# Last two weight units of an output projection, multiplied tile by tile with the router's work between the products

### What does this kernel compute?

```python
def merge_branches(oa, ob, ga, gb, p):
    mix = sigmoid(ga) * (oa @ p['w_proj_a']) + sigmoid(gb) * (ob @ p['w_proj_b'])
    return mix @ p['w_out']                                   # (640, 1024) @ (1024, 1024)
...
    x = x + g1 * rms_norm(merge_branches(oa, ob, ga, gb, p), p['g_post_mix'])
    x = channel_sublayer(x, sh2, sc2, g2, p)
...
def channel_sublayer(x, sh, sc, gt, p):
    h = rms_norm(x, p['g_pre_ffn']) * (1 + sc) + sh
    return x + gt * rms_norm(hierarchical_moe(h, p), p['g_post_ffn'])
...
    lg = t @ p['w_router_group'] + p['b_router_group']        # 4 groups
    le = t @ p['w_router_expert'] + p['b_router_expert']      # 32 experts
```

### What does the change do?

Units 24 and 25 (the second column half) are no longer each multiplied with all tiles. TensorE takes unit 24 and then unit 25 of one tile, then the next tile. Between the two products of tile i (from tile 2 on) it transposes the scaled rows of tile i-2, and the router product of tile 0 stands after tile 3. ScalarE splits unit 25 right after unit 24 and interleaves its copies and squares; VectorE's order follows. GpSimd's code is not touched. Four weight loads that waited for unit 24 and for unit 25 now all wait for the last product, and the store of tile 0's rows is issued earlier. The column buffer `h2T` moves to another place, and ScalarE makes the last half copy that VectorE made.

```diff
-        h2T = at("h2T", D, offset=late_base)
+        h2T = own_slot[:, 0:D]
...
                 for x in range(HL):
-                    sp.wait_ge(tile_mm, 5 * (NS - HL + x + 1))
+                    sp.wait_ge(tile_mm, 5 * (NS - 2 if x == 0 else NS))
                     ring_load(RAW_MIX + 2 * x)
                     ring_load(RAW_MIX + 2 * x + 1)
                     if x == 0:
                         ring_load(9)
+                        store_h2(0)
...
             split_hi(24)
+            split_hi(25)
...
-            split_hi(25)
...
-            for i in range(NT):
-                merged_rows(1, i)
-                if 0 < i < NT - 1:
-                    x1_squares(i - 1)
...
+            merged_rows(1, 0)
+            x1_squares(0)
+            merged_rows(1, 1)
+            x1_squares(1)
+            merged_rows(1, 2)
             h2_columns(0)
-            x1_squares(NT - 2)
+            x1_squares(2)
+            merged_rows(1, 3)
             h2_columns(1)
             logit_rows(0)
             h2_columns(2)
-            x1_squares(NT - 1)
+            x1_squares(3)
+            merged_rows(1, 4)
             logit_rows(1)
             logit_rows(2)
+            x1_squares(NT - 1)
             h2_columns(3)
...
-            transpose_h2(0)
-            transpose_h2(1)
-            router(0)
-            transpose_h2(2)
+            for i in range(NT):
+                if i == 0:
+                    pe.wait_ge(lo_done, 25)
+                pe.wait_ge(y_cp, i + 1)
+                out_product(24, i)
+                if i >= 2:
+                    transpose_h2(i - 2)
+                if i == 0:
+                    pe.wait_ge(lo_done, 26)
+                out_product(25, i).then_inc(tile_mm, 2)
+                if i == 3:
+                    router(0)
             router(1)
             logits(0)
             router(2)
             logits(1)
+            logits(2)
             transpose_h2(3)
-            logits(2)
             transpose_h2(4)
...
-            merged_mean_square(0)
             for i in range(NT):
-                gated(1, i)
                 if i:
                     mean_square(i - 1)
+                merged_mean_square(i)
+                gated(1, i)
+                if 0 < i < NT - 1:
+                    scaled_h(i - 1)
                 new_x(i)
-                if i + 1 < NT:
-                    merged_mean_square(i + 1)
-                if i:
+                if i == NT - 1:
                     scaled_h(i - 1)
+                if 2 <= i < NT - 1:
+                    shifted_h(i - 2)
             mean_square(NT - 1)
-            shifted_h(0)
+            shifted_h(2)
             scaled_h(NT - 1)
```

More of the change, by code:

```diff
@@ L256, in build @@
         rows_ring = at("rows_ring", 10 * UNIT, offset=rows_ring_base)
-        h2T_v = [h2T[:, :], pt[:, 0:D]]
+        h2T_v = [h2T, pt[:, 0:D]]
         rlT = orow[0:NR, 0:2 * P]
@@ L484, in build @@
         h2_part = sem("h2_scaled")
-        h2t_v = sem("last_h2_half_copied_by_vector")
         g_in = [sem(f"gate_slot{i}_landed") for i in range(GATE_SLOTS)]
@@ L778, in all_experts, with store_h2 @@
                     ring_load(j)
+                def store_h2(i):
+                    sp.wait_ge(h2_done, i + 1)
+                    sp.dma_start(h2_d[i * P:(i + 1) * P, :], yr[:, i, :]).then_inc(h2_out, 16)
                 for x in range(HL):
-                    sp.wait_ge(tile_mm, 5 * (NS - HL + x + 1))
+                    sp.wait_ge(tile_mm, 5 * (NS - 2 if x == 0 else NS))
                     ring_load(RAW_MIX + 2 * x)
@@ L787, in all_experts @@
                 ring_load(11)
-                for i in range(NT):
-                    sp.wait_ge(h2_done, i + 1)
-                    sp.dma_start(h2_d[i * P:(i + 1) * P, :], yr[:, i, :]).then_inc(h2_out, 16)
+                for i in range(1, NT):
+                    store_h2(i)
                 sp.wait_ge(h2_part, NT)
@@ L1300, in _ @@
             split_hi(24)
+            split_hi(25)
             def merged_rows(n, i):
-                ac.wait_ge(tile_mm, 5 * (23 + 2 * n) + i + 1)
+                ac.wait_ge(tile_mm, 5 * 23 + i + 1 if n == 0 else 5 * 24 + 2 * (i + 1))
                 if n + i:
@@ L1315, in h2_columns @@
             def h2_columns(i):
-                for j in range(2 if i < NT - 1 else 1):
+                for j in range(2):
                     ac.wait_ge(h2t_done, 2 * i + j + 1)
@@ L1709, in _, with out_product @@
             transpose_mix(NT - 1)
[L1711 to L1728, removed]
+            def out_product(s, i):
+                u = s % 2
+                sl = slice(i * P, (i + 1) * P)
+                return product(bank(i), [(4 * u + kk, kk) for kk in range(4)], whi(s % HL), wlo(s % HL),
+                               lambda k: ah[:, k, sl], lambda k: al[:, k, sl], u == 0, u == 1)
+            for s in (22, 23):
+                pe.wait_ge(lo_done, s + 1)
+                for i in range(NT):
+                    if s == 22:
+                        pe.wait_ge(mh_done, 2 * i + 2)
+                        pe.wait_ge(ml_done, 2 * i + 2)
+                    out_product(s, i).then_inc(tile_mm, 1)
+                if s == 22:
+                    shift = modc[:, :].rearrange("p (j s) -> p j s", s=2)
+                    for k in range(KD):
+                        ins = pe.matmul(bank(7)[0:NR, 0:2], wr_v[:, k, :], shift[:, 24 + k, :], start=(k == 0), stop=(k == KD - 1))
+                    ins.then_inc(rt_mm, 1)
             def transpose_h2(i):
@@ L1742, in router @@
             def router(i):
-                pe.wait_ge(h2t_cp, min(2 * i + 2, 2 * NT - 1))
-                if i == NT - 1:
-                    pe.wait_ge(h2t_v, 1)
+                pe.wait_ge(h2t_cp, 2 * i + 2)
                 pe.wait_ge(rt_cp, i - 1) if i >= 2 else pe.wait_ge(y_cp, 8 + i)
@@ L2290, in shifted_h @@
                 ve.tensor_tensor(yr[:, i, :], yr[:, i, :], br_v[:, 4 + min(i, 1), :], ALU.add).then_inc(h2_done, 1)
-            merged_mean_square(0)
             for i in range(NT):
-                gated(1, i)
                 if i:
                     mean_square(i - 1)
+                merged_mean_square(i)
+                gated(1, i)
+                if 0 < i < NT - 1:
+                    scaled_h(i - 1)
                 new_x(i)
-                if i + 1 < NT:
-                    merged_mean_square(i + 1)
-                if i:
+                if i == NT - 1:
                     scaled_h(i - 1)
+                if 2 <= i < NT - 1:
+                    shifted_h(i - 2)
             mean_square(NT - 1)
-            shifted_h(0)
+            shifted_h(2)
             scaled_h(NT - 1)
[L2305 to L2310, removed]
+            shifted_h(3)
+            shifted_h(4)
             ve.wait_ge(rl_done, NT)
```

### What does the profiler show before the change?

One profiled execution on the slowest core, in us unless ns is written; L12 is line 12 of the kernel. 1 busy time (PEld: TensorE's weight loads), 2 busy tenths in 40 slices (PEclk: granted clock), 3 DMA queues, 4 the chain that ended last, 5 costly groups with the idle time before them and its releaser, 6 DMA issues. The chain is left out here.

```text
span 1118.3 us, 13849 instructions
## 1 busy us (share of the span) xinstructions
PE 1003.4 (90%) x5491; PEld 605.9 (54%) x5491; DVE 355.6 (32%) x634; ACT 281.4 (25%) x534; POOL 145.1 (13%) x226
## 2 busy tenths in 40 slices
PE   4999999999978899999994999997899998677976
PEld 2677778777757788787883333332233333222322
DVE  3553034111378887355176010000000000000007
ACT  4233314321367765112261010000000100000004
POOL 2122222000011210200031010000000010000002
PEclk9899999999989999899996999999899999888998
DMA  9734535454460031545276999999999999999994
GB/s 359 259 114 155 138 113 195 160 179 156 163 208 1 7 127 39 198 124 168 98 315 218 398 414 420 420 421 421 421 421 420 421 420 420 421 420 420 422 420 174
DMA packets 73334, 301.60 MB, mean 270 GB/s; under 512 B 8044, under 2 KB 14317, under 8 KB 48050
## 3 DMA queue, kind: packets, MB, share of 16 engines
q1 hardware_dynamic: 62064, 271.07, 61.5%
q0 software_dynamic: 11040, 29.54, 7.7%
q10 hardware_dynamic: 162, 0.05, 0.0%
HBM read 283.34 MB, written 25.33 MB: 276 GB/s over the span
## 5 line engine op out<-in xcount | busy, mean ns | idle before, releaser
L1439 PE MATMUL psum<-w_hi,act_hi 128*128 128x512 f32 (+1 forms) x480 | 188.6, 393 | 2.8 <-ACT rows L1224 1.4
L1441 PE MATMUL psum<-w_hi,act_lo 128*128 128x512 f32 (+1 forms) x480 | 184.0, 383 | 0.0
L1440 PE MATMUL psum<-w_lo,act_hi 128*128 128x512 f32 (+1 forms) x480 | 183.7, 383 | 0.0
L1836 PE MATMUL psum<-rows_ring,expert_x_columns 128*64 128x512 f32 (+1 forms) x488 | 118.0, 618 | 12.8 <-DMA rows_ring<-in_w_e 9.7
L1836 PE MATMUL psum<-weights_ring,expert_x_columns 128*64 128x512 f32 (+1 forms) x456 | 124.3, 621 | 5.4 <-DMA rows_ring<-in_w_e 4.7
L1370 ACT ACTIVATE expert_y<-psum 128x512 f32<-128x512 f32 x18 | 10.8, 597 | 421.0 <-PE psum L1847 421.0
L1439 PEld LDWEIGHTS psum<-w_hi,act_hi 128*128 128x128 f32 x480 | 90.9, 189 | 32.4 <-issue 14.2
L1441 PEld LDWEIGHTS psum<-w_hi,act_lo 128*128 128x128 f32 x480 | 90.8, 189 | 18.2
L1440 PEld LDWEIGHTS psum<-w_lo,act_hi 128*128 128x128 f32 x480 | 91.1, 190 | 16.2
L1970 DVE TENSOR_TENSOR w_lo<-raw_mix,w_hi 128x2048 fp32r<-128x2048 f32 (+1 forms) x24 | 52.9, 2202 | 146.3 <-ACT w_hi L1119 146.3
L1836 PE MATMUL psum<-raw_mix,expert_x_columns 128*64 128x512 f32 (+1 forms) x272 | 77.9, 636 | 4.3 <-DMA raw_mix<-in_w_e 1.9
(11 more groups left out here) (361 smaller groups left out, 1396.0 us busy)
## 6 DMA issues: line engine op xcount, KB each, us to landing
rows_ring<-in_w_e SPq DMA_DIRECT2D x71, 1024.0 KB, 27.6
weights_ring<-in_w_e SPq DMA_DIRECT2D x63, 1024.0 KB, 27.4
raw_mix<-in_w_e SPq DMA_DIRECT2D x36, 1024.0 KB, 26.7
raw_mix<-in_w_in SPq DMA_DIRECT2D x16, 1024.0 KB, 5.7
raw_mix<-in_w_ada SPq DMA_DIRECT2D x16, 1024.0 KB, 6.8
expert_slot_of_its_own<-in_w_e SPq DMA_DIRECT2D x11, 1024.0 KB, 28.6
pt<-in_w_e SPq DMA_DIRECT2D x11, 1024.0 KB
ada_first<-in_w_ada SPq DMA_DIRECT2D x8, 1024.0 KB, 12.9
```

The lines of the kernel that those rows point to most:

```text
L1439: pe.matmul(out, a_hi(ka_), w_hi[:, kw, :], start=s, stop=False)
L1440: pe.matmul(out, a_hi(ka_), w_lo[:, kw, :], start=False, stop=False)
L1441: ins = pe.matmul(out, a_lo(ka_), w_hi[:, kw, :], start=False, stop=e)
L1836: ins = pe.matmul(out[x * w:(x + 1) * w, :], expert_xT[:, a:a + w], ring(slots[x % len(slots)])[:, kk * 512:(kk + 1) * 512], start=(k == 0 ...
```

### What were the times without the change?

| stretch, us | PE busy, us | DVE busy, us | ACT busy, us | granted clock | DMA share | GB/s |
|---|---|---|---|---|---|---|
| 540 to 545 | 5.00 | 0.00 | 2.57 | 1.00 | 0.00 | 0 |
| 555 to 560 | 5.00 | 0.00 | 0.00 | 1.00 | 1.01 | 428 |
| 570 to 575 | 4.71 | 4.86 | 3.93 | 1.00 | 0.24 | 46 |
| 580 to 585 | 5.00 | 3.76 | 2.61 | 1.00 | 0.98 | 408 |
| 590 to 595 | 0.00 | 4.45 | 0.00 | 0.79 | 0.46 | 179 |
| 600 to 605 | 4.02 | 4.34 | 0.23 | 0.50 | 0.17 | 34 |
| 616 to 700 | 83.55 | 8.51 | 7.93 | 1.00 | 1.01 | 411 |
| 700 to 800 | 87.90 | 7.60 | 7.18 | 0.93 | 1.01 | 421 |
| 1000 to 1090 | 73.29 | 6.31 | 7.05 | 0.96 | 1.01 | 421 |

### Did it help?

Change in run time: +0.76%.

The changed kernel took 1128.14 us (median of four runs, 1127.36 to 1131.99), the kernel before 1121.06 us in runs taken beside them. The ratio is 1.0076, 95% interval 1.0058 to 1.0095: slower by 8.5 us by the ratio (6.5 to 10.7), 7.1 us by the medians. The forecast was 1130.5 us, range 1126 to 1134.

A forecast was written before the change was run, and what follows sets the result against it. The expert-weight stream sets the end and starts once the router logits are read. Products 11.3 us late and a tail of 14.6 against 16.7 us put the logits 9 us later: 1130.5 us, range 1126 to 1134.

The forecast's parts named there:

- The time follows the moment at which the logits are read: Expert-weight stream, kernel's end: it shifts with the reading of the router logits, about 598.4 us, 9 us later than before.
- TensorE waits in a loop, because GpSimd takes the second root of a tile only after the first root of the next: Output products, second column half: rounds of about 9.2 us against 6.5 without stalls; last product ends near 583.9 us, 11.3 late.
- The tail behind the last product shrinks to 14.6 us: From last product to router logits: tile 4's roots, scaling, transposes and two router groups take 14.6 us, against 16.7 before.
- The loads that now wait for the last product still land before the numbers come: Weight loads moved behind the last product: two of them still land before the expert numbers arrive; no size given.
- Strongest way to the other side: no stall, and a bare last chain, 1120.7 us: If TensorE never stalls and last tile's chain takes 11 us: products end 577.5, logits 588.5, time 1120.7 us; faster 0.03.

The follow-up runs named there:

- pairs of products alone, second roots late: Changed kernel with transposes and router put back behind the last product, ScalarE, VectorE and store order to suit: 1125.06 us, ratio 1.0042 to the kernel before.
- pairs of products alone, second roots first: Changed kernel with transposes and router behind the last product, GpSimd's second root before the next tile's first, new rows before scaling: 1120.53 us, ratio 1.0005.

### Why was the prediction right, and where two of its terms were off?

The kernel became slower because the routing result, on which the long stream of expert weights waits, came 9.1 us later, and the stream, with the DMA engines at a share of 1.01 from 615 to 1090 us, could not make it up. The last product of the output projection ended 8.8 us later than before. Of this, 5.2 us is work put ahead of it: three groups of eight transposes at 1.04 to 1.09 us and one router group of 1.94. Two waits, of 1.73 and 1.72 us, in which TensorE stood between two products for rows that had not been scaled, make another 3.45 us. The last 0.2 us were not traced.

- *The time follows the moment at which the logits are read.* By the ratio it did, in every kernel. By the medians the kernel with the filled tail does not show it, so its gain is shown at the logits and at the loads that need the expert numbers (issued 2.9 us earlier), and not in the time:

| kernel | logits later than before, us | time above before, us (from the ratio) | by the medians, us |
|---|---|---|---|
| the change | 9.1 | 8.5 (6.5 to 10.7) | 7.1 |
| the change, waits of TensorE in the tail filled | 6.1 | 6.3 (4.5 to 8.0) | 7.7 |
| pairs of products alone, second roots late | 4.6 | 4.7 (3.0 to 6.4) | 4.4 |
| the change, second roots and scaling first | 3.8 | 2.8 (1.3 to 4.3) | 3.6 |
| pairs of products alone, second roots first | -0.5 | 0.6 (-1.2 to 2.5) | 0.2 |

- *TensorE waits in a loop, because GpSimd takes the second root of a tile only after the first root of the next.* The loop was there, and the second root was the last thing to be waited for: in the first round VectorE stood 0.96 us for it before the scaling. Behind it lies a hold that the prediction left out: the diff itself puts VectorE's scaling of a tile behind the next tile's sum of squares and multiplication, which ended only at 558.45 us. By an estimate from these rows, the root moved alone would have taken about 0.96 us out of the wait of 1.73. With the second root and the scaling both moved ahead, the last product ended 3.9 us earlier and the logits came 5.3 us earlier; neither was moved alone. The term was also mis-sized: the prediction put a round, the way from one tile's last product to the next, at 9.2 us, three times. Two rounds took 8.3 us, and the third, 8.5 us, held no wait at all, since the router work of tile 0 filled it. The second root took 0.54 us, where 0.7 to 1.7 had been put down from the kernel before. The root of 1.56 us there ran beside an instruction of VectorE that began 0.13 us ahead of it:

```profile
567.26 1.28 DVE L2282 SCALAR_TENSOR_TENSOR rows<-yrow,stat,rows 128x1024 f32<-128x1024 f32 x1
```

In the three rounds of the changed kernel VectorE stood still while the second root ran. So the last product ended at 581.3 us, not at 583.9.

- *The tail behind the last product shrinks to 14.6 us.* This step failed: it took 16.9 us, against 16.7 before. The chain of tile 4 had been added up at full clock. TensorE waited 0.5 and 2.2 us for tiles 3 and 4, the granted clock fell to 0.50, and three groups took 3.0 us longer. With transposes that nobody reads put into these waits, the clock stayed at 1.00 and the tail took 14.0 us. The Trainium skill, in "TensorE: Matmul & The Clock Gate", Part 1, says of the clock that "the default state is throttled, and activity releases the throttle"; this case's trace agrees, with 1.00 in the filled tail and 0.50 behind the waits.
- The two errors, 2.6 us too much in the products and 2.3 us too little in the tail, cancelled. That the logits came at 598.2 us where 598.4 had been forecast is largely luck.
- *The loads that now wait for the last product still land before the numbers come.* Borne out as far as the runs show it: with the pairs of products, the second roots first and the same four waiting loads, the time was that of the kernel before (1.0005, 0.9989 to 1.0022). In the changed kernel, the six loads of 1024 KB and four stores of 512 KB issued between 581.4 and 593.4 us are 8.4 MB. By an estimate from the GB/s of its trace in stretches of 5 us, the DMA engines had moved as much by 605 us; the loads that need the expert numbers were issued at 611.9 us.
- *Strongest way to the other side: no stall, and a bare last chain, 1120.7 us.* With the second roots and the scaling first, no wait was left between the products, and the last one ended at 31.9 us from the copy of tile 4's first column half, which is 577.4 us counted as in the changed kernel, where this way had put 577.5. But the chain behind it took 15.5 us and not 11, and the kernel was still 2.8 us slower than before. In that chain stood a wait of 2.8 us, behind which the granted clock stood at 0.68, and a second root of 1.46 us beside an instruction of VectorE. What keeps this kernel behind the one before is the 5.2 us of work ahead of the last product: the pairs of products with that work behind them, and the second roots first, came level. What a kernel with the roots first and a filled tail would take was not tried.

### What carries over to other kernels?

Work that is moved into the gaps ahead of a stage's last product delays that product, and with it the chain that hangs on the last tile; here, where that chain set the end, it did not pay. Before interleaving tiles over several in-order engines, follow one full round through every engine, also those that the edit leaves alone: here two lines on GpSimd that the edit left alone, together with the new place of VectorE's scaling, set the pace of the new schedule. And price a tail in which TensorE waits at both levels of the clock: it cost 3.0 us here.

### What did the runs show of the hardware?

- The granted clock fell from 1.00 to 0.50 behind two short waits, of 0.5 and 2.2 us, to a mean of 0.68 from 585 to 590 us behind a single wait of 2.8 us in the kernel with the roots first, and to a mean of 0.78 from 580 to 585 us behind one of 4.2 us in the kernel with the pairs alone. With twenty transposes that nobody reads in the two waits it stayed at 1.00, and it did so in the kernel before, whose longest wait between the last product and the last router group was 1.0 us.
- How long GpSimd's root of one column took went with what VectorE was doing. Of the 60 roots in the traces of the six kernels, 36 began 0.13 to 0.18 us behind the start of an instruction of VectorE, and every one of them ended 0.39 to 0.44 us behind that instruction's end: 0.92 to 0.95 us beside one of 0.7, 1.45 or 1.46 beside one of 1.2, 1.52 to 1.56 beside one of 1.3. The other 24 took 0.54 or 0.55 us, also after 5.17 us of idleness. No run changed this overlap alone. Rows of the changed kernel:

```profile
557.77 0.68 DVE L2277 TENSOR_TENSOR yrow<-yrow,brow 128x512 f32<-128x512 f32 x1
557.93 0.93 POOL L997 TENSOR_TENSOR stat<-stat,half 128x1 f32<-128x1 f32 x1 [4.37 <-DVE stat L2285]
558.84 0.54 POOL L1001 TENSOR_TENSOR stat<-stat,half 128x1 f32<-128x1 f32 x1
...
586.82 1.21 DVE L2303 TENSOR_TENSOR yrow<-yrow,brow 128x1024 f32<-128x1024 f32 x1
586.98 1.45 POOL L1001 TENSOR_TENSOR stat<-stat,half 128x1 f32<-128x1 f32 x1 [2.55 <-DVE stat L2289]
```

The last pair stands in the chain of the last tile: VectorE begins to shift the rows of tile 2 just ahead of the root of tile 4. What the root would gain if that shift came later, some 0.9 us by these rows, was not tried.
